# State-space stage: turned copies made by ScalarE, phase sums on VectorE, kernel products on column tiles

## What was changed

- `BS` and its eight products per quarter are gone. After `b{q}` ScalarE copies the state inputs from PSUM into `z2` with the halves exchanged (one negated), two halves for each of two banks.
- The table `CS` is gone. ScalarE turns `Zs` into `Zr` (four copies from SBUF to SBUF per quarter), and `yp` multiplies `Zr` with `CL`. `Zs` is now computed ahead of `Zc`.
- The sums `zin + z2` are done by VectorE and no longer by GpSimd; the second bank goes first in the scans.
- The kernel products `K` go to one bank, on four column tiles (32 partitions apart), and follow the state inputs in every quarter; ScalarE reads them with four copies where there were two.
- `turn_inputs` no longer waits for the phase products of the quarter before.

```diff
-        CS2 = t4("CS", [P, 2, NG, LAGS, CH])
-        BM, BS, U, zin, z2, Zc, Zs, TT = (wr[:, :, i * P:(i + 1) * P] for i in range(KD))
+        BM, Zr, U, zin, z2, Zc, Zs, TT = (wr[:, :, i * P:(i + 1) * P] for i in range(KD))
...
             @block.gpsimd
...
                     pool.did(g.tensor_tensor(Kt[:, :, 0, :], Kt[:, :, 0, :], dd[:, gs, :], ALU.add), f"K{q}")
-                    for bnk in range(2):
-                        dve.wait(g, f"rot{q}_{bnk}")
-                        part = slice(4 * bnk, 4 * bnk + 4)
-                        pool.did(g.tensor_tensor(zin[:, part], zin[:, part], z2[:, part], ALU.add), f"zin{q}_{bnk}")
...
             @block.tensor
...
                 def turn_inputs(q):
-                    if q > 0:
-                        dve.wait(t, f"rot{q - 1}_1")
                     turn_rows(q)
                     turn_decode(q)
...
-                        t.matmul(ps[x // 4][:, (x % 4) * P:(x % 4 + 1) * P], BM[:, x, :], U[:, x, :], start=True, stop=True)
-                        mm = t.matmul(ps[2 + x // 4][:, (x % 4) * P:(x % 4 + 1) * P], BS[:, x, :], U[:, x, :], start=True, stop=True)
+                        mm = t.matmul(ps[x // 4][:, (x % 4) * P:(x % 4 + 1) * P], BM[:, x, :], U[:, x, :], start=True, stop=True)
                     pe.did(mm, f"b{q}")
...
                     if q == 0:
                         turn_decode(0)
-                        state_inputs(0)
-                    else:
+                    state_inputs(q)
+                    if q > 0:
                         act.wait(t, f"yp{q - 1}")
                     dve.wait(t, f"CL{q}")
                     for x in range(NG):
-                        mm = t.matmul(ps[4 + x // 4][0:CH, (x % 4) * P:(x % 4 + 1) * P], Bb[:, gs[x], :],
+                        j = 32 * (x % 4)
+                        mm = t.matmul(ps[4][j:j + CH, (x // 4) * P:(x // 4 + 1) * P], Bb[:, gs[x], :],
                                       CL[:, x, 0:LAGS, :].rearrange("p k c -> p (k c)"), start=True, stop=True)
                     pe.did(mm, f"K{q}")
-                    if q > 0:
-                        state_inputs(q)
...
                     dve.wait(t, f"zc{q}")
+                    act.wait(t, f"Zr{q}")
                     pool.wait(t, f"K{q}")
...
-                        mm = t.matmul(dst, Zs[:, x, :], CS[:, x].rearrange("p k c -> p (k c)"), start=False, stop=True)
+                        mm = t.matmul(dst, Zr[:, x, :], CL[:, x, 1:LAGS + 1, :].rearrange("p k c -> p (k c)"), start=False, stop=True)
...
             @block.scalar
+                def turn(dst, src, to, of, sign, name):
+                    act.did(a.activation(dst[0:ST, to, :], src[ST:P, of, :], ACT.Copy, scale=sign))
+                    act.did(a.activation(dst[ST:P, to, :], src[0:ST, of, :], ACT.Copy, scale=-sign), name)
...
-                        act.did(a.activation(BM[:, part, :], src, ACT.Copy))
-                        act.did(a.activation(BS[:, part, 0:ST], src[:, :, ST:P], ACT.Copy))
-                        act.did(a.activation(BS[:, part, ST:P], src[:, :, 0:ST], ACT.Copy, scale=-1.0), f"BM{q}_{bnk}")
+                        act.did(a.activation(BM[:, part, :], src, ACT.Copy), f"BM{q}_{bnk}")
+                    pe.wait(a, f"b{q}")
+                    for bnk in (1, 0):
+                        if bnk == 0:
+                            dve.wait(a, f"direct{q}_0")
+                        src = ps[bnk][:, :].rearrange("p (g n) -> p g n", g=4)
+                        turn(z2, src, slice(4 * bnk, 4 * bnk + 4), slice(0, 4), 1.0, f"turned{q}_{bnk}")
                     pe.wait(a, f"K{q}")
...
-                    for bnk in range(2):
-                        act.did(a.activation(Kt[:, 4 * bnk:4 * bnk + 4].rearrange("c g k n -> c (g k n)"), ps[4 + bnk][0:CH, :], ACT.Copy), f"Kt{q}")
+                    for j in range(4):
+                        act.did(a.activation(Kt[:, j::4].rearrange("c g k n -> c g (k n)"),
+                                             ps[4][32 * j:32 * j + CH, 0:2 * P].rearrange("c (g n) -> c g n", g=2), ACT.Copy), f"Kt{q}")
...
                         act.did(a.activation(ada_row[:, c * 512:(c + 1) * 512], ps[4 + c][:, :], ACT.Copy), f"ada_row{q}")
+                    dve.wait(a, f"Zs{q}")
+                    for bnk in range(2):
+                        part = slice(4 * bnk, 4 * bnk + 4)
+                        turn(Zr, Zs, part, part, -1.0, f"Zr{q}")
                     pe.wait(a, f"yp{q}")
...
             @block.vector
...
-                    table(CS, Wt[:, :, 0:LAGS, :], LC, q2, q1, LAGS, ALU.subtract, None, first=1)
...
                     pe.wait(v, f"b{q}")
                     v.wait_ge(e_land[q % 2], 32 * (q // 2 + 1))
-                    for bnk in range(2):
-                        part = slice(4 * bnk, 4 * bnk + 4)
-                        src, turned = (ps[x + bnk][:, :].rearrange("p (g n) -> p g n", g=4) for x in (0, 2))
-                        tt(zin[:, part], src, Ec[:, part, 1:NCH + 1], ALU.mult)
-                        tt(z2[:, part], turned, Es[:, part, 1:NCH + 1], ALU.mult, f"rot{q}_{bnk}")
+                    half_of = [slice(0, 4), slice(4, 8)]
+                    for bnk, part in enumerate(half_of):
+                        if bnk == 1:
+                            act.wait(v, f"turned{q}_1")
+                        dve.did(v.tensor_tensor(zin[:, part], ps[bnk][:, :].rearrange("p (g n) -> p g n", g=4), Ec[:, part, 1:NCH + 1], ALU.mult), f"direct{q}_{bnk}")
+                    for bnk in (1, 0):
+                        part = half_of[bnk]
+                        act.wait(v, f"turned{q}_{bnk}")
+                        dve.did(v.tensor_tensor(z2[:, part], z2[:, part], Es[:, part, 1:NCH + 1], ALU.mult), f"phase{q}_{bnk}")
+                    for bnk in (1, 0):
+                        part = half_of[bnk]
+                        dve.wait(v, f"phase{q}_{bnk}")
+                        dve.did(v.tensor_tensor(zin[:, part], zin[:, part], z2[:, part], ALU.add), f"zin{q}_{bnk}")
...
-                    for x in range(NG):
-                        pool.wait(v, f"zin{q}_{x // 4}")
+                    for x in (4, 5, 6, 7, 0, 1, 2, 3):
+                        dve.wait(v, f"zin{q}_{x // 4}")
...
-                    tt(Zc[:, :, :], zs[:, :, 0:NCH], Ec[:, :, 0:NCH], ALU.mult)
-                    dve.did(v.tensor_tensor(Zs[:, :, :], zs[:, :, 0:NCH], Es[:, :, 0:NCH], ALU.mult))
+                    tt(Zs[:, :, :], zs[:, :, 0:NCH], Es[:, :, 0:NCH], ALU.mult, f"Zs{q}")
+                    dve.did(v.tensor_tensor(Zc[:, :, :], zs[:, :, 0:NCH], Ec[:, :, 0:NCH], ALU.mult))
```

More of the change, by code:

```diff
@@ L1611, in _ @@
                 for q in range(4):
-                    gs, Es = slice(q * NG, (q + 1) * NG), Es2[:, q % 2]
+                    gs = slice(q * NG, (q + 1) * NG)
                     act.wait(g, f"Kt{q}")
@@ L1665, in _ @@
                 for q in range(4):
-                    gs, CL, CS = [q * NG + x for x in range(NG)], CL2[:, q % 2], CS2[:, q % 2]
+                    gs, CL = [q * NG + x for x in range(NG)], CL2[:, q % 2]
                     dve.wait(t, f"W{q}")
@@ L1795, in tables, with table @@
                     gs = slice(q * NG, (q + 1) * NG)
-                    CL, CS = CL2[:, q % 2], CS2[:, q % 2]
-                    def table(dst, tmp, lam, x, y, n, op, name, first=0):
+                    CL = CL2[:, q % 2]
+                    def table(dst, tmp, lam, x, y, n, op, name):
                         shape = [P, NG, n, CH]
-                        lr_, li_ = (lam[:, c, gs, first:first + n].unsqueeze(3).to_broadcast(shape) for c in range(2))
+                        lr_, li_ = (lam[:, c, gs, 0:n].unsqueeze(3).to_broadcast(shape) for c in range(2))
                         tt(dst, lr_, x.unsqueeze(2).to_broadcast(shape), ALU.mult)
```

## What the kernel has to compute

```python
lam_bar = jnp.exp(lam * dt)
b_bar = ((lam_bar - 1) / lam)[..., None] * b
bu = jnp.einsum('blgc,gpc->blgp', uf.astype(jnp.complex64), b_bar)
bu = bu.at[:, 0].add(lam_bar * x0)
a = jnp.broadcast_to(lam_bar, bu.shape)
_, xs = lax.associative_scan(combine, (a, bu), axis=1)    # x = a * x_before + bu
y = jnp.real(jnp.einsum('blgp,gcp->blgc', xs, c))
y = y + d.astype(f32).reshape(S5_GROUPS, S5_CH_PER_GROUP) * uf
```

## The kernel as it stood

| what | value |
|---|---|
| time, median of 3 runs | 1124.18 us (1122.35 to 1125.21) |
| profiled execution: its time, its span | 1123.22 us, 1121.4 us |
| TensorE (PE) busy in the span | 1028.8 us (92%) |
| VectorE (DVE) / ScalarE (ACT) / GpSimd (POOL) busy | 582.7 / 355.5 / 232.2 us |
| mean granted TensorE clock, share of full speed | 0.945 |
| state-space stage in the span | about 506.5 to 617.8 us |

### One profiled run, no edit

How to read it: one execution, slowest core, us unless ns; L and a number is a source line. 1 busy time by engine, 2 the same in 40 slices (tenths; PEclk the granted TensorE clock), 3 DMA queues, 4 the chain that set the end, 5 groups by cost and what they waited for, 6 DMA issues and landing times. The chain is left out here.

```text
span 1121.4 us, 15597 instructions
## 1 busy us (share of the span) xinstructions
PE 1028.8 (92%) x5452; PEld 607.6 (54%) x5452; DVE 582.7 (52%) x1300; ACT 355.5 (32%) x729; POOL 232.2 (21%) x374
## 2 busy tenths in 40 slices
PE   3899999899999889977998999999968999999995
PEld 3466666544587677766887545344433333333342
DVE  3243345777334865567894253456675433323348
ACT  6121221103411264342232433333212433333333
POOL 0100000058342244413111100002232211112350
PEclk9899999989999889797998899999959999999998
DMA  9685626201011420026771920031267767799674
GB/s 332 203 214 195 236 64 235 76 39 76 38 15 30 84 71 1 1 85 238 264 271 25 350 83 20 38 106 65 67 170 273 271 238 245 247 335 361 210 282 162
DMA packets 126997, 177.10 MB, mean 158 GB/s; under 512 B 37471, under 2 KB 81748, under 8 KB 126905
## 3 DMA queue, kind: packets, MB, share of 16 engines
q1 hardware_dynamic: 117510, 147.03, 39.4%
q0 software_dynamic: 6496, 18.96, 5.0%
q10 hardware_dynamic: 2906, 10.02, 2.2%
HBM read 129.06 MB, written 45.85 MB: 156 GB/s over the span
## 5 line engine op out<-in xcount | busy, mean ns | idle before, releaser
L371 PE MATMUL bank<-hw 128*128 128x344 f32 x576 | 170.8, 459 | 3.8 <-ACT hw L555 3.8
L371 PEld LDWEIGHTS bank<-hw 128*128 128x128 f32 x576 | 110.5, 193 | 62.5 <-issue 6.3
L2252 PE MATMUL bank<-hw,H 128*64 (+1 forms) x608 | 136.6, 603 | 2.4 <-DVE H L2381 2.4
L456 PE MATMUL bank<-hw 128*128 128x512 f32 x256 | 115.6, 608 | 4.3 <-ACT qkvT L583 4.3
L2759 PE MATMUL bank<-hw 128*128 128x512 f32 x232 | 106.5, 602 | 0.5 <-DVE hw L1975 0.5
L2252 PEld LDWEIGHTS bank<-hw,H 128*64 128x64 f32 x608 | 44.1, 139 | 90.2 <-issue 90.1
L456 PEld LDWEIGHTS bank<-hw 128*128 128x128 f32 x256 | 64.6, 256 | 51.0 <-issue 32.6
L2364 ACT ACTIVATE hw<-hw 128x2048 f32 x19 | 36.3, 1912 | 112.1 <-PE bank L2252 89.7
L2273 PE MATMUL bank<-yy,H 128*64 (+1 forms) x160 | 69.3, 598 | 2.2 <-ACT H L2343 2.2
L2387 DVE COPY H<-bank 128x256 f32<-128x256 f32 x19 | 8.1, 424 | 110.9 <-PE bank L2233 110.9
L2273 PE MATMUL bank<-V,H 128*64 128x512 f32 x144 | 65.7, 599 | 0.0
(11 more groups left out here) (590 smaller groups left out, 1896.5 us busy)
## 6 DMA issues: line engine op xcount, KB each, us to landing
ys_d<-ZO SPq DMA_DIRECT2D x18, 1024.0 KB, 13.0
yy<-in_w_down SPq DMA_DIRECT2D x16, 1024.0 KB, 11.4
hw<-in_w_gate SPq DMA_DIRECT2D x16, 1024.0 KB, 7.8
hw<-in_w_up SPq DMA_DIRECT2D x16, 1024.0 KB, 11.4
ys_d<-H ACTq DMA_DIRECT2D x19, 512.0 KB, 6.6
hw<-in_w_in SPq DMA_DIRECT2D x4, 2048.0 KB, 8.8
yy<-in_w_ada SPq DMA_DIRECT2D x4, 2048.0 KB, 8.4
hw<-in_w_ada SPq DMA_DIRECT2D x8, 1024.0 KB, 12.0
```

The source lines that it names most:

```text
L371: mm = t.matmul(ps[3 * (m % 2) + s][:, 0:SEG], w_ring[:, q % 2, k, (m % 4) * P:(m % 4 + 1) * P], hT[:, k, s * SEG:(s + 1) * SEG], start=(k ...
L456: mm = t.matmul(ps[b % 4][0:n, :], tok, w_ring[:, q % 2, k, :], start=(k == 0), stop=(k == KD - 1))
L2252: mm = t.matmul(ps[2 + p][lane, :], xT[p][:, k, lane], wgu[:, bass.ds(bufs[j], 1), k, :].rearrange("p o n -> p (o n)"), start=(k == 0), st ...
```

## Forecast, written ahead of the run

The prediction took TensorE as the limit in a middle quarter. Three later quarters at 0.9 us longer, less 2.2 us in the first, came to about half a microsecond slower; 3.5 us for the clock gave 1128.0 us, range 1120.5 to 1132.5.

## Measured

Change in run time: +1.2%.

The changed kernel is slower: 1136.43 us median of four runs (1132.11 to 1140.63) against 1123.26 us (1119.32 to 1125.21) for the kernel before, also four runs. The ratio is 1.0125, 95% interval 1.0099 to 1.0150.

The account below looks back on a forecast made before the run.

Parts of the forecast that it names:

- TensorE is the limit, so products that go away are worth their time: Middle quarter: TensorE busy 25.91 of 26.00 us; halving the state products saves about 1.8 us, column tiles perhaps another microsecond.
- ScalarE enters the chain twice: TensorE idles about 1.3 us for the first copied weights; later the outputs wait for `Zr`, four copies of 0.5-0.6 us.
- The outputs start about 1 us later, a later quarter gets 0.9 us longer: Later quarters: `Zr` copies behind the `ada_row` copies start outputs about 1 us later; net roughly 0.9 us longer each.
- The first quarter gets 2.2 us shorter: First quarter: about 2.2 us shorter, its state products at half clock and VectorE's second table ahead of the phases.
- The clock adds 3.5 us, since gaps bring dips: New TensorE gaps in every quarter: one or two dips of about 1.5 us in two or three quarters, 3.5 us added.
- VectorE's table is worth nothing: Middle quarter: VectorE's work saved by dropping table `CS` gains nothing unless it had delayed TensorE.
- The forecast direction: Whole kernel: slower by over 0.3% at chance 0.43, against 0.36 within 0.3% and 0.21 faster by over 0.3%.

## Looking back

### Why the time rose, and where the prediction went wrong

The main cause is ScalarE's place in TensorE's order of work. The change moved the exchange of real and imaginary halves from TensorE and VectorE to ScalarE, and ScalarE works in its own order: the kernel products are copied only behind the turned state inputs, and `Zs` is turned only behind the copies of `ada_row`, the result of the `ada` products, which wait for TensorE. TensorE, busy 22.73 of 22.82 us in a middle quarter before, now stands idle three times in each: 1.4 us ahead of the state inputs, 1.9 us ahead of the `ada` products, 1.9 us (3.9 in the last quarter) ahead of the outputs. Its idle time in the stage rose from 9.8 to 24.7 us. This was shown by changing the order alone: with the turns of `Zs` put ahead of the `ada_row` copies the kernel took 1129.31 us in place of 1136.43, and with the phase tables' load put ahead of the adaLN weights as well 1125.39 us, a ratio of 1.0018 (0.9993 to 1.0043) to the kernel before, with all the changed arithmetic in place. In the last of these TensorE's idle time in the stage fell to 18.1 us, and its busy time from 101.42 to 95.42 us with the same instructions, since fewer of them ran at half clock: the order of work had cost twice, by waits and by the slow stretches that came with them.

- *TensorE is the limit, so products that go away are worth their time.* Half right. The products went: the state inputs took 1.95 us (537.85 to 539.80) in place of 3.65, and the kernel products on column tiles 0.63 in place of 1.92, about 3 us a quarter, by that some 12 us in the stage. But TensorE's busy time stayed (101.53 to 101.42 us), as the stage's mean clock fell from 0.88 to 0.80; and an engine that waits has no use for less work.
- *ScalarE enters the chain twice.* It entered three times. The prediction had the wait ahead of the state inputs (1.3 us foretold, 1.4 measured) and that for `Zr`, the turned `Zs`. It missed that the `ada` products wait for `Kt`, the copied kernel products, which ScalarE now copies behind four turned copies of the state inputs. With the copies into `Kt` put ahead of those turned copies, alone, the kernel took 1130.96 us, and with the second set of state products put back in place of the turned copies 1130.76 us: 5.5 us or so hung on this wait and the slow stretch behind it.
- *The outputs start about 1 us later, a later quarter gets 0.9 us longer.* This is the step that failed worst. Counted from the end of the weights' transposes, the outputs of the second quarter started at 19.2 us (536.46 to 555.63) and not at 15.3 (541.80 to 557.08): 3.9 us later. The three later quarters grew by 6.6, 5.5 and 3.9 us, 16.0 in all; the prediction had 2.7 for them and 3.5 more for the clock. The copies themselves were sized nearly rightly (four in 2.6 us); what was not seen is that each wait delays the next trigger, since ScalarE's order hangs on TensorE's products and theirs on ScalarE.
- *The first quarter gets 2.2 us shorter.* It got 1.1 us shorter (33.36 to 32.27).
- *The clock adds 3.5 us, since gaps bring dips.* The dips came, and were mis-sized (the kernel before had some too, in its first and its last quarter): the outputs of the second quarter took 8.3 us (555.63 to 563.90) at a mean clock of 0.65 where the first quarter's took 5.5 (528.95 to 534.47) at 1.00, and such stretches stood behind two waits in each later quarter. In all, the slow stretches took back the 12 us of products that were gone, where 3.5 us was forecast (an estimate: some 12 us of products were gone, and busy time stayed). That gaps alone bring them was argued, and one run speaks against it: with the waits filled by products that nobody reads the clock still fell in two of the three later quarters, with TensorE busy in every microsecond around the falls, and the median did not move (1136.19 us). Where the filled kernel kept its clock, in the last quarter, that quarter took 25.06 us in place of 29.47. The Trainium skill (TensorE: Matmul & The Clock Gate, Part 1) calls half rate the idle state; the filled quarter does not agree, and the measurement decides. What lowers the clock there stays open: shortly ahead of the falls the engine had done products with 8 or 9 columns, but the last quarter had those too.
- *VectorE's table is worth nothing.* Right: with the second table `CS` and its product back and the turns of `Zs` gone, VectorE had 84.74 us of work in the stage in place of 70.24 and the kernel took 1127.71 us, 8.7 us less than the changed kernel and no more than with the turns moved ahead and no table (1129.31 us).

The forecast direction was the right one; the range ended at 1132.5 us and the time was 1136.43.

Not tried: the kernel products put back ahead of the state inputs, where they had filled TensorE's wait; the column tiles, or the sums on VectorE, alone; and a kernel with all three waits removed. So what each of these is worth stays open, and so does whether the changed arithmetic can beat the kernel before.

### What to carry to other kernels

Work that is moved to an engine with idle time joins that engine's order: before counting what it saves, write down for each moved instruction what stands ahead of it there, what that waits for, and who waits behind it. Where the busy engine waits for the idle one and the idle one for the busy one, every delay goes round in each pass, and moving two groups of instructions can be worth as much as the arithmetic saved (here 11 us of time against some 12 us of products). A gain that stops short after one repair is a reason to read the next wait: here it was a load, harmless as long as nothing on the limiting engine hung on it.

### What the runs showed of the hardware

- A copy by ScalarE from one half of the partitions to the other took 0.59 us from PSUM and 0.63 us from SBUF for 64x512; a 128x512 copy from PSUM that stays on its partitions took 0.59 us too.
- Eight kernel products (128x16 weights, 128 columns, 16 instructions in float32) took 0.63 us on four column tiles of one bank, and 1.92 us in the kernel before, on one column tile and two banks.
- In the kernel with filled waits TensorE's clock fell to half with the engine busy in every microsecond around the fall (1.00, 0.89, 0.50 from 546 to 549 us), and stayed full over a whole quarter (25.06 us). In the changed kernel, each fall in the later quarters up to their output products began in a wait of 1.9 to 3.9 us or within a microsecond of its end; behind the waits of 1.4 us none came. In the kernel before, one came behind a wait of 1.2 us (until 532.66 us; from 533 to 536 us the mean clock was 0.63). So the length of a wait alone does not tell.
- The eight scans of the second quarter took 2.88 us in place of 3.67. Before, one of them took 1.44 us, in each quarter while an add by GpSimd ran, and the others 0.39 to 0.43; now that GpSimd no longer adds beside them, the longest took 0.68. Whether its adds held that one back was not tried.
